# The streams' cross-attention, interleaved with the prompt's value products

## The diff under test

The streams' four steps are cut into parts (scores, softmax, turn, product, back) and placed between the prompt products on all three engines. The scores of step 0 go behind the transposes of the third prompt block. The streams' products go into the upper half of `ps2`, their transposes back into the upper half of `ps3`; `ps0` and `ps1` stay with the prompt. The turned probabilities get a buffer of their own, `spt`. Value steps 1 and 3 are placed anew, the second half of step 1 in the space of `raw`; so the first two slots of `ox` are loaded later, behind product `V1`, and the values of step 3 behind `o7`. `PRODUCT` and `PART` give each product and each evacuated part its place in the count.

```diff
         vcs = [[at(f"vc{s}_{m}", o, [P, 2, D]) for m, o in enumerate(os)]
-               for s, os in enumerate(((W_O + T20, W_O + T20 + T8), (W_O + 3 * T20, A_O + 3 * T8 + T20 + T8)))]
+               for s, os in enumerate(((W_O + T20, W_O + T20 + T8), (W_O + 3 * T20, 0)))]
+        vcs.append(vcs[0])
+        vcs.append([vcs[1][0], at("vc3_1", A_O + 3 * T8 + T20 + T8, [P, 2, D])])
+        spt = at("spt", MASK_O, [P, SEQ])
+
+        def order(*names):
+            return {n: i + 1 for i, n in enumerate(names)}
+
+        PRODUCT = order("o0", "o1", "o2", "V0", "o3", "X0", "o4", "o5", "V1", "o6", "X1", "o7", "V2", "X2", "V3", "X3")
+        PART = order("o0", "o1", "o2", "o3", "X0", "o4", "o5", "o6", "X1", "o7", "X2", "X3")
...
-            load_slots(sp, COUNT["ox"][0], COUNT["ox"][0] + 2)
...
-                    sp.dma_start(vcs[p % 2][m][:], io["vc"][p][:, 2 * m:2 * m + 2, :]).then_inc(vc_in[p % 2], 16)
+                    sp.dma_start(vcs[p][m][:], io["vc"][p][:, 2 * m:2 * m + 2, :]).then_inc(vc_in[p % 2], 16)
...
             cached_keys(1)
-            sp.wait_ge(S["o_ready"], DT)
+            sp.wait_ge(S["w_lo"], COUNT["ox"][0])
             cached_values(1)
-            sp.wait_ge(S["kc_used"], 1)
+            sp.wait_ge(S["sp_ready"], 5)
             sp.wait_ge(kc_in[1], 16)
             cached_keys(3)
-            for p in range(2, 4):
-                sp.wait_ge(S["vc_used"], p - 1)
-                cached_values(p)
+            sp.wait_ge(S["o_ready"], PRODUCT["V0"])
+            cached_values(2)
+            sp.wait_ge(S["o_ready"], PRODUCT["V1"])
+            load_slots(sp, COUNT["ox"][0], COUNT["ox"][0] + 2)
+            sp.wait_ge(S["o_ready"], PRODUCT["o7"])
+            cached_values(3)
             load_slots(sp, COUNT["ox"][0] + 2, NSLOT - NMS)
...
+
+            def prompt_high(c):
+                act.wait_ge(S["o_ready"], PRODUCT[f"o{c}"])
                 nc.scalar.activation(oth[:, c, 0:SEQ], ps[c % 2][:, 0:SEQ], ACT.Copy).then_inc(S["oh_ready"], 1)
...
+            def stream_exp(p):
+                act.wait_ge(S["mx_ready"], 3 * p + 11)
+                nc.scalar.activation(pex[0][:, 0:2 * NMEM], pex[0][:, 2 * NMEM:4 * NMEM], ACT.Exp, bias=nmx[:, 0, 0:1],
+                                     accum_out=sm[:, 0, 0:1]).then_inc(S["ex_ready"], 1)
+
+            def stream_turned(p):
+                act.wait_ge(S["ptp_ready"], p + 5)
+                nc.scalar.activation(spt[:], ps[3][:, 0:SEQ], ACT.Copy).then_inc(S["pt_in"], 1)
+
+            def stream_product(p):
+                act.wait_ge(S["o_ready"], PRODUCT[f"V{p}"])
+                nc.scalar.activation(ost[:], ps[2][:, 512:512 + NMEM], ACT.Copy).then_inc(S["ost_in"], 1)
+
+            def stream_high(p):
+                act.wait_ge(S["o_ready"], PRODUCT[f"X{p}"])
+                nc.scalar.activation(oth[:, :, SEQ + 32 * p:SEQ + 32 * p + 32].rearrange("p (h k) t -> p h k t", k=2),
+                                     ps[3][:, 512:768].rearrange("p (k h t) -> p h k t", k=2, h=XH), ACT.Copy).then_inc(S["oh_ready"], 1)
+
+            def first_high(s):
+                act.wait_ge(S["sp_ready"], 7)
+                hi_part(act, 0, COUNT["ox"][0] + s)
+
+            stream_exp(0)
+            prompt_high(0)
+            stream_turned(0)
+            prompt_high(1)
+            prompt_high(2)
+            stream_exp(1)
+            stream_product(0)
+            prompt_high(3)
+            stream_high(0)
+            stream_turned(1)
+            prompt_high(4)
+            prompt_high(5)
+            stream_exp(2)
+            stream_product(1)
+            prompt_high(6)
+            stream_high(1)
+            stream_turned(2)
+            prompt_high(7)
+            stream_exp(3)
+            stream_product(2)
+            stream_high(2)
+            first_high(0)
+            stream_turned(3)
+            first_high(1)
+            stream_product(3)
+            stream_high(3)
...
+            def prompt_low(c):
+                dve.wait_ge(S["oh_ready"], PART[f"o{c}"])
                 nc.vector.tensor_tensor(otl[:, c, 0:SEQ], ps[c % 2][:, 0:SEQ], oth[:, c, 0:SEQ].bitcast(F32), ALU.subtract)\
...
+            def stream_maximum(p):
                 dve.wait_ge(S["sp_ready"], p + 5)
                 if p:
                     dve.wait_ge(S["ex_ready"], p + 16)
-                nc.vector.tensor_tensor(pex[1][:, 0:2 * NMEM], ps[2][:, 0:2 * NMEM], xmask[:], ALU.add).then_inc(S["mx_ready"], 1)
+                else:
+                    dve.wait_ge(S["ptp_ready"], 3)
+                nc.vector.tensor_tensor(pex[0][:, 2 * NMEM:4 * NMEM], ps[2][:, 0:2 * NMEM], xmask[:], ALU.add).then_inc(S["mx_ready"], 1)
...
+            def stream_low(p):
+                dve.wait_ge(S["oh_ready"], PART[f"X{p}"])
...
+                                        ps[3][:, 512:768].rearrange("p (k h t) -> p h k t", k=2, h=XH),
...
+            dve.wait_ge(S["xm_in"], 16)
+            stream_maximum(0)
+            stream_normed(0)
+            prompt_low(0)
+            prompt_low(1)
+            stream_maximum(1)
+            prompt_low(2)
+            stream_normed(1)
+            prompt_low(3)
+            stream_low(0)
+            prompt_low(4)
+            stream_maximum(2)
+            prompt_low(5)
+            stream_normed(2)
+            prompt_low(6)
+            stream_low(1)
+            prompt_low(7)
+            stream_maximum(3)
+            stream_normed(3)
+            stream_low(2)
+            stream_low(3)
...
+            def stream_scores(p):
+                pe.wait_ge(kc_in[p % 2], 16 * (p // 2) + 16)
+                if p == 0:
+                    pe.wait_ge(S["ex_ready"], 3 * XH)
+                for k in range(2):
+                    for h in range(XH):
+                        last = nc.tensor.matmul(ps[2][32 * h:32 * h + 32, 0:2 * NMEM], qt[:, 2 * h + k, SEQ + 32 * p:SEQ + 32 * p + 32],
+                                                kcs[p][:, 2 * h + k, :], start=(k == 0), stop=(k == 1), tile_position=(0, 32 * h))
+                last.then_inc(S["sp_ready"], 1)
...
-            pe.wait_ge(S["pt_in"], 4)
-            for c in range(DT):
-                if c >= 2:
-                    pe.wait_ge(S["ol_ready"], c - 1)
+                elif i == 2:
+                    stream_scores(0)
+
+            def prompt_product(c):
+                if c == 0:
+                    pe.wait_ge(S["pt_in"], 4)
+                elif c >= 2:
+                    pe.wait_ge(S["ol_ready"], PART[f"o{c - 2}"])
...
                 pe.wait_ge(S["pt_in"], p + 5)
                 pe.wait_ge(vc_in[p % 2], 32 * (p // 2) + 32)
                 for m in range(4):
+                        last = nc.tensor.matmul(ps[2][32 * h:32 * h + 32, 512:512 + NMEM], spt[:, P * m + 32 * h:P * m + 32 * h + 32],
+                                                vcs[p][m // 2][:, m % 2, NMEM * h:NMEM * h + NMEM], start=(m == 0), stop=(m == 3),
                                                 tile_position=(0, 32 * h))
...
-                    pe.wait_ge(S["ol_ready"], p + 8)
+                    pe.wait_ge(S["ol_ready"], PART[f"X{p - 1}"])
+                    last = nc.tensor.transpose(ps[3][:, 512 + P * k:512 + P * k + P], ost[:, P * k:P * k + P], const("ident"))
                 last.then_inc(S["o_ready"], 1)
+            prompt_product(0)
+            stream_turn(0)
+            prompt_product(1)
+            stream_scores(1)
+            prompt_product(2)
+            stream_product(0)
+            prompt_product(3)
+            stream_back(0)
+            stream_turn(1)
+            prompt_product(4)
+            stream_scores(2)
+            prompt_product(5)
+            stream_product(1)
+            prompt_product(6)
+            stream_back(1)
+            stream_turn(2)
+            prompt_product(7)
+            stream_scores(3)
+            stream_product(2)
+            stream_back(2)
+            stream_turn(3)
+            stream_product(3)
+            stream_back(3)
```

(43 more changed lines are left out.)

## The program it belongs to

```python
q = (xn @ w_q_x).reshape(B, T, N_XHEADS, XHEAD_DIM)
s = jnp.einsum('bthd,bmhd->bhtm', q, mem_k).astype(jnp.float32) * (XHEAD_DIM ** -0.5)
pw = jax.nn.softmax(s, -1)
o = jnp.einsum('bhtm,bmhd->bthd', pw, mem_v).reshape(B, T, D_MODEL)
return o @ w_o_x
```

## The kernel as it stood

| what | value |
|---|---|
| time, median of 3 (range) | 1578.06 us (1575.41 to 1578.76) |
| profiled execution: time, span | 1572.33 us, 1570.6 us |
| mean granted TensorE clock (of full speed) | 0.978 |
| TensorE matmuls busy | 1476.5 us, 94% of the span |
| VectorE, ScalarE, GpSimd busy | 814.1, 453.7, 522.2 us |
| granted clock from 980 to 996, 996 to 1016, 1016 to 1026, 1026 to 1036 us | 0.88, 1.00, 0.77, 0.55 |
| TensorE busy from 996 to 1036 us | 28.8 us of 40 |
| DMA rate from 996 to 1006, 1006 to 1016, 1016 to 1026 us | 370, 309, 269 GB/s |

### Its profile

One profiled execution on the slowest core, in us unless ns is written; L12 is line 12 of the kernel. 1 busy time (PEld: TensorE's weight loads), 2 busy tenths in 40 slices (PEclk: granted clock), 3 DMA queues, 4 the chain that ended last, 5 costly groups with the idle time before them and its releaser, 6 DMA issues.

```text
span 1570.6 us, 34374 instructions
## 1 busy us (share of the span) xinstructions
PE 1476.5 (94%) x13994; PEld 1399.3 (89%) x13994; DVE 814.1 (52%) x1216; ACT 453.7 (29%) x718; POOL 522.2 (33%) x342
## 2 busy tenths in 40 slices
PE   5999999999888899989999998799999999999997
PEld 5999999989767899976799996389999999999997
DVE  5489999864897766335533433447221112211248
ACT  4322222333572222313222213313332122211221
POOL 3455453014011000001455540135445344443542
PEclk9999999999999999999999999989999999999999
DMA  4222227223343101226231335511222222222223
GB/s 154 74 70 80 75 72 103 82 70 118 131 141 89 17 14 15 67 74 216 106 134 67 127 133 230 220 62 67 67 80 73 74 78 69 79 69 80 71 77 106
DMA packets 78239, 146.44 MB, mean 93 GB/s; under 512 B 43776, under 2 KB 48512, under 8 KB 75712
## 3 DMA queue, kind: packets, MB, share of 16 engines
q1 hardware_dynamic: 70928, 128.08, 25.5%
q0 software_dynamic: 4496, 16.78, 3.1%
q10 hardware_dynamic: 2720, 0.20, 0.1%
HBM read 127.97 MB, written 15.09 MB: 91 GB/s over the span
## 4 chain that ended last, share of the span: by engine, by line
PE 32%; issue 20%; POOL 10%; DVE 5%; ACT 2%; POOLq 0%; SPq 0%; DMA 0%; DVEq 0%; ACTq 0%
PE ps L443 13%; PE ps L554 12%; POOL wlo L421 8%; PE ps L362 2%; POOL hdl L2135 2%; PE ps L2362 1%; PE ps L2281 1%; PE ps L2371 0%; PE ps L2306 0%; ACT pex L1496 0%; DVE ht L2006 0%; PE ps L2419 0%; PE ps L2444 0%; DVE pex L1915 0%; DVE mx L1907 0%
## 5 line engine op out<-in xcount | busy, mean ns | idle before, releaser
L421 POOL TENSOR_TENSOR wlo<-raw,whi 128x1024 fp32r<-128x1024 f32 x141 | 362.2, 2569 | 473.0 <-ACT whi L410 472.7
L410 ACT ACTIVATE whi<-raw 128x1024 fp32r<-128x1024 f32 x149 | 157.1, 1055 | 289.2 <-PE ps L443 279.8
L443 PE MATMUL ps<-fnl,whi 128*128 128x320 f32 x704 | 160.7, 309 | 0.0
L443 PE MATMUL ps<-fnh,whi 128*128 128x320 f32 x704 | 160.5, 309 | 0.0
L443 PE MATMUL ps<-fnh,wlo 128*128 128x320 f32 x704 | 160.4, 309 | 0.0
L443 PE MATMUL ps<-xnl,whi 128*128 128x320 f32 x672 | 155.9, 313 | 4.2 <-POOL wlo L421 4.2
L443 PE MATMUL ps<-xnh,whi 128*128 128x320 f32 x672 | 154.3, 311 | 0.0
L443 PE MATMUL ps<-xnh,wlo 128*128 128x320 f32 x672 | 154.2, 311 | 0.0
L443 PEld LDWEIGHTS ps<-xnl,whi 128*128 128x128 f32 x672 | 113.5, 190 | 6.4 <-POOL wlo L421 4.7
L443 PEld LDWEIGHTS ps<-fnl,whi 128*128 128x128 f32 x704 | 117.7, 188 | 0.3
L443 PEld LDWEIGHTS ps<-fnh,wlo 128*128 128x128 f32 x704 | 117.8, 188 | 0.0
(11 more groups left out here) (378 smaller groups left out, 3081.2 us busy)
## 6 DMA issues: line engine op xcount, KB each, us to landing
raw<-in_slots SPq DMA_DIRECT2D x157, 512.0 KB, 3.5
mem_w<-in_slots POOLq DMA_DIRECT2D x16, 512.0 KB, 4.2
kc<-in_kc SPq DMA_DIRECT2D x4, 2048.0 KB, 9.4
vc<-in_vc SPq DMA_DIRECT2D x8, 1024.0 KB, 7.1
xin<-in_x SPq DMA_DIRECT2D x4, 640.0 KB, 7.4
tmp_g<-tmp POOLq DMA_DIRECT2D x8, 320.0 KB, 2.5
tmp_m<-pr POOLq DMA_DIRECT2D x8, 320.0 KB, 2.8
m1t<-tmp_m SPq DMA_DIRECT2D x1, 2560.0 KB, 13.6
```

The source lines that it names most:

```text
L410: nc.scalar.activation(whi[s][:].rearrange("p a b -> p (a b)"), raw[s][:], ACT.Copy).then_inc(S["w_hi"], 1)
L421: on.tensor_tensor(wlo[s][:].rearrange("p a b -> p (a b)"), raw[s][:], whi[s][:].rearrange("p a b -> p (a b)").bitcast(F32), ALU.subtract) ...
L443: last = nc.tensor.matmul(cut(ps[s], h, n), a[:, k, :], b[:, k, h * w:(h + 1) * w], start=(k == 0 and q == 0), stop=(k == k_tiles - 1 and ...
```

## A guess before measuring

TensorE was taken as the bound behind the streams: 26.6 us of work to the end of `o7`, then a non-overlapping tail, start `ox` near 1018 instead of 1029.2, 11 us earlier; forecast 1566.5 us, between 1561.5 and 1571.0.

## Timing with the edit

Faster: a run takes 0.83% less time than it did.

The changed kernel takes 1563.8 us (median of four, 1560.25 to 1565.34) against 1576.8 us before: ratio 0.9917, 95% interval 0.9898 to 0.9937. The forecast was 1566.5 us, between 1561.5 and 1571.0.

What follows compares the result with a forecast made beforehand.

Steps and rivals of the forecast that it cites:

- one step after another: Streams behind the prompt products: beyond 22.2 us of TensorE work, TensorE waits on a chain of softmax, evacuations and transposes.
- TensorE's work up to the last prompt product: Up to the end of `o7`: prompt products, two score groups, three turns, two value products, two transposes back, 26.6 us.
- The row of 15.97 us for the prompt products: Prompt products from 979.80 us, filling TensorE for 15.97 us; counted as 16.0 us of its work up to `o7`.
- The tail: Behind `o7`, can't overlap: last values' load, last product, its evacuation, transposes back, two evacuations; `ox` starts near 1018.
- The load: Last values, requested only behind `o7`: one 1 MB transfer took 7.1 us to land, the pair estimated at 8.
- The product behind it: Last value product, in the stretch behind `o7` once the last values have landed: 1.9 us.
- microsecond or two: At the start of `ox`: a higher granted clock may add a microsecond or two to the gain.
- The other side: Stream steps hold TensorE's in-order queue about 9 us each, prompt products wait: 52 us, about 3 slower, 1581; slower: 0.03.

## Review

### Why the prediction was right, and what it had wrong

The forecast was 1566.5 us, 11.6 below the 1578.06 known for the kernel before. The changed kernel took 1563.8, 13.0 below the 1576.8 measured beside it. The main cause is step 0 of the streams. Before, 6.7 us lay between the end of the last prompt product (995.77 us) and the first turn of the streams, the transposes of their probabilities (1002.46): an evacuation, the scores of step 0 and their softmax, and TensorE waited 4.8 us of that. Now other TensorE work runs beside them. And the scores of step 0 fill a wait in the prompt's softmax, behind which TensorE keeps its full clock through the prompt products. With all steps in turn and only these scores moved ahead of the prompt products the kernel took 1564.8 us, 11.3 below before; with the same new buffers and loads but the scores late it took 1577.0, nothing gained; with the steps interleaved but these scores late it took 1570.4, about 6.3 below.

**That the streams wait "one step after another" was the wrong picture.** The prediction took the streams for a chain with a full softmax exposed in every step. In the kernel before only the first step was so, with a wait of 3.37 us; the last waited 1.54 us on its softmax. Between them the steps overlapped already: scores and value products of neighbouring steps lay under the softmax, and from one turn to the next TensorE waited 0.34 + 0.57 = 0.91 us of 5.80 (timeline of TensorE in the kernel before, 995 to 1030 us: start, length, engine, line; in brackets the idle time before it and what ended it):

```profile
1002.46 0.66 PE L2381 MATMUL ps<-cst,pex 128*128 128x128 f32 x4 [3.37 <-DVE pex L1935]
1003.05 1.92 PE L2371 MATMUL ps<-kc,qt 128*32 128x512 f32 x16
...
1008.27 0.66 PE L2381 MATMUL ps<-cst,pex 128*128 128x128 f32 x4
1008.85 1.92 PE L2371 MATMUL ps<-kc,qt 128*32 128x512 f32 x16
1011.11 1.93 PE L2389 MATMUL ps<-vc,pt 128*32 128x256 f32 x32 [0.34 <-PE ps L2371]
1013.62 0.44 PE L2399 MATMUL ps<-cst,ost 128*128 128x128 f32 x2 [0.57 <-ACT ost L1523]
1014.07 0.66 PE L2381 MATMUL ps<-cst,pex 128*128 128x128 f32 x4
```

So interleaving steps 1 to 3 brought little: 43.2 to 40.6 us, from the end of the prompt's last normalise to `ox`, with the scores of step 0 early. In both of these runs the last load sets the end; without a late load the gain stays open. The two parts of the change partly replace each other. With the scores late, interleaving brings 7.1 us (53.1 to 46.0); with the steps in turn, early scores bring 9.95 (53.1 to 43.2); both together bring 12.6 to 12.8, not 17.

**TensorE's work up to the last prompt product was forecast at 26.6 us and measured 24.0** (985.10 to 1009.09). Most of the miss is the clock. The row of 15.97 us for the prompt products held a stretch at a granted clock of 0.60; the prediction summed it as if the length were the work's own. In the run with the steps in turn and early scores the same products took 14.0 us, at a clock of 1.00. The other 0.6 us is the net of small terms: right behind other matmuls a turn took 0.44 us instead of 0.66 and a pair of transposes back 0.22 instead of 0.44, while the prompt products, cut into eight pieces, took 14.8 us instead of 14.0.

Of the 9.95 us that early scores bring with the steps in turn, 5.15 is hidden scores and softmax and about 4.4 is matmuls that ran at the full of the two levels (2.4 GHz) instead of partly at the half (1.2 GHz). The split is read from the lengths of rows; no run varied the clock alone. And 1.6 of the 4.4 is no gain over the kernel before: the turn and the scores behind the first softmax took 4.19 us with late scores and 2.34 with early ones, but 2.56 in the kernel before, where the clock hadn't fallen there. The page "TensorE: Matmul & The Clock Gate" of the Trainium skill (Part 1) says that the gate has these two levels and goes by how busy the array has been. Ahead of the prompt products the two runs agree: with the scores late TensorE waited 3.7 us ahead of the last prompt turn, and the granted clock was 0.77 and then 0.55; with them early the longest wait was 1.8 us, and it was 1.00.

**The tail was forecast at 11.5 us and took 14.1** (1009.09 to 1023.18). That the last load sets it was right: with the last values requested before the end of the prompt products, behind the second value product (`V1`), in the space of dead keys, the kernel took 1558.05 us against 1562.36 beside it, and the wait for the load was gone. The load was sized well (8 us estimated, 8.14 measured). The product behind it was not, 3.31 us instead of 1.9: the clock fell again (0.70 from 1015.10 to 1020.10) while TensorE waited 2.9 us for the values. The rest of the miss, 1.2 us, is mostly the issue of the load and the evacuations and transposes at the end. For such a load "DMA: Bandwidth & Descriptors" of the Trainium skill (Rules for kernel authors) says: "Issue the DMA early, do compute, wait on its semaphore late". The run with the earlier request agrees.

It is luck that the two misses, 2.6 us too much and 2.6 too little, cancel: 38.1 us measured from the first prompt product to `ox` where 38.1 was summed. The "microsecond or two" from the clock at the start of `ox` came as 1.1 us (541.4 to 540.2 us from there to the end). The other side, prompt products held up by every step, did not come about: TensorE had no wait between its first prompt product and the end of `o7`.

A small part the prediction passed over: before the change the normalise of the last stream step took 2.02 us instead of 0.49, while GpSimd made the first low parts of `ox`:

```profile
1016.38 4.68 POOL L421 TENSOR_TENSOR wlo<-raw,whi 128x1024 fp32r<-128x1024 f32 x2 [75.69 <-ACT whi L410]
...
1019.33 2.02 DVE L1935 TENSOR_SCALAR pex<-pex,rs 128x512 f32<-128x512 f32 x1
```

After the change the low parts come behind it, and all four take 0.49. "Advanced Engine Details and Errata" of the Trainium skill (VectorE Performance Modes) says that VectorE's second SBUF port is shared with GpSimd, so that GpSimd's instructions and those of VectorE that use both ports block each other. The two traces fit that, but no run varied it alone.

### What to carry to other kernels

Look first at the one place in a pipeline where nothing overlaps, its first step: starting that step's first matmul in an existing wait brought 9.95 us of the 12.6 to 12.8 that it and the interleaving brought together (us from the prompt's last normalise to `ox`). Before summing busy times, read the granted clock of the stretch; a row at half clock is not the price of the work. And when the compute chain gets shorter, the last load becomes the end: request it as soon as any dead buffer can hold it, but not ahead of a load that is needed sooner.

### What was not expected of the hardware

Sixteen matmuls of 1.9 us in all (the scores of step 0), put into a wait of the prompt's softmax, changed the time of others that followed: the prompt products took 14.00 us with them and 16.21 without. Without them TensorE was busy 1.63 of 5 us, waited 3.7 us at a stretch, and the clock was 0.77 and then 0.55, though TensorE was busy all of the next 5 us; with them it was busy 2.06 of 5 us, its longest wait was 1.8 us, and the clock stayed at 1.00.

But the length of a wait does not tell by itself whether the clock falls. In the kernel before, TensorE waited 3.37 us for the softmax of step 0, and the scores of step 1 behind it took 1.92 us, at a clock of 1.00. With the steps in turn and late scores in the changed kernel it waited 3.29 us for the same softmax, and the same scores took 3.24 us, at 0.59. In the 5 us up to the end of the wait TensorE had been busy 1.64 us in the one and 1.71 in the other. The second of them, from its timeline:

```profile
1001.70 0.97 PE L2446 MATMUL ps<-cst,pex 128*128 128x128 f32 x4 [3.29 <-DVE pex L1982]
1002.60 3.24 PE L2414 MATMUL ps<-kc,qt 128*32 128x512 f32 x16
```

With the last values requested behind `V1` and the steps interleaved, the clock fell at the start of `ox` (0.66 for 5 us) though the longest wait ahead of it was 1.3 us; there TensorE had been busy 2.37 of 5 us:

```profile
1011.54:1016.54 5.00, 2.37 (x34) 1.21 (x34) 0.56 (x2) 2.68 (x5) 4.44 (x2) 1.00 0.12 26
1016.54:1021.54 5.00, 4.80 (x22) 4.81 (x23) 0.46 (x1) 0.00 (x0) 0.24 (x1) 0.66 0.55 185
```

Nor was a full clock at the start of `ox` a lasting gain. With the steps in turn and late scores it was 1.00 there, and 0.66 in the first trace of the change, yet from there to the end they took 540.3 and 540.2 us: in the former the clock fell to 0.84 and 0.82 in two stretches of 5 us from 60 us on.
